# A weight ring of four whole pieces turned into a pool of sixteen half-piece cells

### What is the reference?

```python
def first_block(...):
    for i in range(2):
        z = rms_norm(h, norm_g[i]) @ w_in[i]        # 2048 x 14 chunks of 512 (and a tail)
        o_a, o_b, o_c = three mixers of the columns of z
        mixed = concatenate([o_a * silu(g_a), o_b * silu(g_b), o_c * silu(g_c)])
        h = h + mixed @ w_o[i]                      # 4 chunks
        h = h + (p[i] @ w_ple[i]) * sigmoid(h @ w_pg[i])   # 4 chunks
    return rms_norm(h, final_g)

def _layer(x, ctx, c, c_ctx, ...):                  # second part, one layer
    sh1, sc1, gt1, sh2, sc2, gt2 = split((silu(c) @ w_ada + b_ada), 6)
    ...
```

### Which lines change?

The ring and the buffer of high parts become one pool of 16 cells of half a piece (128 x 1024 f32, 512 KB). In the layers, cells 0 to 9 take the loads, in turn, and hold the low parts; cells 10 to 15 take the high parts, in turn. Weights and modulation pieces are loaded by halves, and each half is given back when its second block is used, by a count that TensorE or VectorE raises (`half_done`). A load waits for the half ten before it, a conversion for the weight half six before it. After the layers the pool is used as the old two buffers; the key loads then wait for the last half in their cells (`left_by`).

```diff
+RAW, HIGH = 10, 6
+HALF = PIECE // 2
...
+            for half in range(2):
+                w_at[l, q, half] = (len(halves), n_split)
+                halves.append((CHUNK0[f"{name}{l}"] + (ORD[c] if name == "in" else c), j, half))
+                n_split += 1
...
+def left_by(cell):
+
+    if cell < RAW:
+        return RING_DONE[max(i for i in range(len(RING)) if i % RAW == cell)]
+    return RING_DONE[W_HALF[max(w for w in range(RING_SPLIT) if w % HIGH == cell - RAW)]]
...
-        ring, ring_r = two_views("ring", [P, PIECES, PIECE])
-        high_plain, high = two_views("high", [P, PIECES, PIECE])
+        pool_f, pool_r = two_views("pool", [P, RAW + HIGH, HALF])
+        ring, ring_r = (v[:, 0:2 * PIECES, :].rearrange("p (b i) n -> p b (i n)", i=2) for v in (pool_f, pool_r))
+        high_plain, high = (v[:, 2 * PIECES:, :].rearrange("p (b i) n -> p b (i n)", i=2) for v in (pool_f, pool_r))
...
-            for c, j, b, u in RING:
-                if u >= 1:
-                    sp.wait_ge(piece_used[b], u)
-                sp.dma_start(ring[:, b, :], t["stream"][c, j]).then_inc(piece_full[b], 16)
+            for i, (c, j, half) in enumerate(RING):
+                if i >= RAW:
+                    who, count = RING_DONE[i - RAW]
+                    sp.wait_ge(half_done[who], count)
+                sp.dma_start(pool_f[:, i % RAW, :], t["stream"][c, j, :, HALVES[half]]).then_inc(half_full[i % RAW], 16)
             def load_key(m, j):
 
                 b, n_ = key_piece(m, j)
-                sp.wait_ge(piece_used[b], RING_USED + n_)
+                if n_:
+                    sp.wait_ge(piece_used[b], n_)
+                else:
+                    for i in range(2):
+                        who, count = left_by(2 * b + i)
+                        sp.wait_ge(half_done[who], count)
                 sp.dma_start(ring[:, b, :], t["stream"][KEYS0 + m, j]).then_inc(piece_full[b], 16)
...
             # TensorE, products(l, q, blocks)
             for kk in blocks:
                 k = PIECE_KT * j + kk
-                w = weights(b, kk * CHUNK, CHUNK)
+                w = layer_weights(l, q, kk)
                 if kk % 2 == 0:
-                    pe.wait_ge(piece_low[b], 2 * n_ + kk // 2 + 1)
+                    pe.wait_ge(half_low, W_AT[l, q, kk // 2][1] + 1)
...
-                if kk == PIECE_KT - 1:
-                    mm.then_inc(piece_used[b], 1)
+                if kk % 2:
+                    mm.then_inc(half_done["pe"], 1)
...
             # ScalarE, split(l, q)
-            b, u, n_ = W_AT[l, q]
-            sc.wait_ge(piece_full[b], 16 * (u + 1))
-            for half in HALVES:
-                sc.copy(high[:, b, half], ring[:, b, half]).then_inc(piece_high[b], 1)
+            for half in range(2):
+                i, w = W_AT[l, q, half]
+                sc.wait_ge(half_full[i % RAW], 16 * (i // RAW + 1))
+                if w >= HIGH:
+                    sc.wait_ge(half_done["pe"], RING_DONE[W_HALF[w - HIGH]][1])
+                sc.copy(pool_r[:, RAW + w % HIGH, :], pool_f[:, i % RAW, :]).then_inc(half_high, 1)
```

More of the change, by code:

```diff
@@ L125, in ada_chunk, with parts_of @@
     return 4 * l + n - 3 if ada_both(a) else 8 + 8 * l + (n if n < 3 else n - 4)
+RAW, HIGH = 10, 6
+HALF = PIECE // 2
+def parts_of(q):
+    if q == OUT_SLOT + 4:
+        return [(q, (0, 1)), (q + 1, (0, 1))]
+    if q == OUT_SLOT + 5:
+        return [(q - 1, (2, 3)), (q, (2, 3))]
+    return [(q, range(PIECE_KT))]
 def layer_order():
-    pieces, w_at, a_at = [], {}, {}
-    used, split = [0] * PIECES, [0] * PIECES
+    halves, w_at, a_at = [], {}, {}
+    n_split = 0
     for l in range(DEPTH):
@@ L139, in layer_order @@
             for n, slots in enumerate(ADA_SLOTS):
                 for part, slot in enumerate(slots):
[L141 to L150, removed]
+                    for half in range(2) if slot == q else ():
+                        a_at[l * ADA_LAYER + n, part, half] = len(halves)
+                        halves.append((ADA0 + ada_chunk(l * ADA_LAYER + n), part, half))
@@ new lines, in layer_order @@
+    done = {}
+    n_pe = n_dve = 0
+    for l in range(DEPTH):
+        for q in range(SLOTS):
+            for p, blocks in parts_of(q):
+                for half in range(2):
+                    if 2 * half in blocks:
+                        n_pe += 1
+                        done[w_at[l, p, half][0]] = ("pe", n_pe)
+            for n, slots in enumerate(ADA_SLOTS):
+                for part, slot in enumerate(slots):
+                    for half in range(2) if slot == q else ():
+                        a = l * ADA_LAYER + n
+                        if ada_both(a):
+                            n_pe += 1
+                            done[a_at[a, part, half]] = ("pe", n_pe)
+                        else:
+                            n_dve += 1
+                            done[a_at[a, part, half]] = ("dve", n_dve)
@@ new lines, in layer_order, with piece_done @@
+    assert len(done) == len(halves)
+    return halves, w_at, a_at, [done[i] for i in range(len(halves))], n_split
+RING, W_AT, A_AT, RING_DONE, RING_SPLIT = layer_order()
+W_HALF = [W_AT[l, q, half][0] for l in range(DEPTH) for q in range(SLOTS) for half in range(2)]
+def piece_done(l, q):
+    return max(RING_DONE[W_AT[l, q, half][0]][1] for half in range(2))
+def left_by(cell):
+    if cell < RAW:
+        return RING_DONE[max(i for i in range(len(RING)) if i % RAW == cell)]
+    return RING_DONE[W_HALF[max(w for w in range(RING_SPLIT) if w % HIGH == cell - RAW)]]
@@ L204, in build_program @@
         piece_full = [sem(f"piece_full{j}") for j in range(PIECES)]
-        piece_high = [sem(f"piece_high{j}") for j in range(PIECES)]
-        piece_low = [sem(f"piece_low{j}") for j in range(PIECES)]
         piece_used = [sem(f"piece_used{j}") for j in range(PIECES)]
+        half_full = [sem(f"half_full{r}") for r in range(RAW)]
+        half_high = sem("half_high")
+        half_low = sem("half_low")
+        half_done = {"pe": sem("half_done_pe"), "dve": sem("half_done_dve")}
         evac = [sem(f"evac{i}") for i in range(2)]
@@ L251, in weights, with layer_weights @@
             return high[:, j, c0:c0 + n], ring_r[:, j, c0:c0 + n]
+        def layer_weights(l, q, kk):
+            i, w = W_AT[l, q, kk // 2]
+            c0 = kk % 2 * CHUNK
+            return pool_r[:, RAW + w % HIGH, c0:c0 + CHUNK], pool_r[:, i % RAW, c0:c0 + CHUNK]
         def product(pe, out, lhs, rhs, start, stop):
@@ L266, in split_act, with key_split @@
             b, n_ = key_piece(m, j)
-            sc.wait_ge(piece_full[b], 16 * (RING_USED + n_ + 1))
-            for half in HALVES:
-                sc.copy(high[:, b, half], ring[:, b, half]).then_inc(piece_high[b], 1)
+            sc.wait_ge(piece_full[b], 16 * (n_ + 1))
+            for i, half in enumerate(HALVES):
+                if m == 0:
+                    who, count = left_by(2 * PIECES + 2 * b + i)
+                    sc.wait_ge(half_done[who], count)
+                sc.copy(high[:, b, half], ring[:, b, half]).then_inc(half_high, 1)
+        def key_split(m, j):
+            return RING_SPLIT + 2 * (PIECES * m + j)
         def split_dve(dve, m, j):
@@ L274, in split_dve @@
             for i, half in enumerate(HALVES):
-                dve.wait_ge(piece_high[b], 2 * (RING_SPLIT[b] + n_) + i + 1)
-                dve.tensor_tensor(ring_r[:, b, half], ring[:, b, half], high[:, b, half], ALU.subtract).then_inc(piece_low[b], 1)
+                dve.wait_ge(half_high, key_split(m, j) + i + 1)
+                dve.tensor_tensor(ring_r[:, b, half], ring[:, b, half], high[:, b, half], ALU.subtract).then_inc(half_low, 1)
         def ada_pe(pe, a, j):
-            b, u = A_AT[a, j]
             if a >= 1 and j == 0:
@@ L283, in ada_pe @@
                 pe.wait_ge(ada_done, a)
-            pe.wait_ge(piece_full[b], 16 * (u + 1))
             for q in range(PIECE_KT):
+                i = A_AT[a, j, q // 2]
+                if q % 2 == 0:
+                    pe.wait_ge(half_full[i % RAW], 16 * (i // RAW + 1))
                 k = PIECE_KT * j + q
                 mm = pe.matmul(ps[32 * q:32 * q + 2, 7, :], cols[:, C_SILU + 2 * k:C_SILU + 2 * k + 2],
-                               ring[:, b, q * CHUNK:(q + 1) * CHUNK], start=(j == 0), stop=(j == 3), tile_position=(0, 32 * q))
-            mm.then_inc(piece_used[b], 1)
+                               pool_f[:, i % RAW, q % 2 * CHUNK:(q % 2 + 1) * CHUNK], start=(j == 0), stop=(j == 3), tile_position=(0, 32 * q))
+                if q % 2:
+                    mm.then_inc(half_done["pe"], 1)
         def ada_sum(dve, a, j):
-            b, u = A_AT[a, j]
             if j == 0 and a >= 1:
                 dve.wait_ge(ada_turned, a)
-            dve.wait_ge(piece_full[b], 16 * (u + 1))
             for q in range(PIECE_KT):
-                w, by = ring[:, b, q * CHUNK:(q + 1) * CHUNK], col(C_SILU + 2 * (PIECE_KT * j + q))
+                i = A_AT[a, j, q // 2]
```

(60 more changed lines are left out.)

### Where does the old version spend its time?

The page is one execution under the profiler, slowest core; times in us unless marked ns, Lnnn a source line. Parts: engine busy times, 40 slices in busy tenths (PEclk is TensorE's granted clock), DMA queues, the critical chain, the costliest instruction groups (busy, mean ns, idle before and its releaser), DMA issues. The chain is left out here.

```text
span 2092.9 us, 23241 instructions; the slowest of 8 cores (2043.5 to 2092.9 us)
## 1 busy us (share of the span) xinstructions
PE 1796.7 (86%) x9345; PEld 1296.0 (62%) x9345; DVE 1135.0 (54%) x2079; ACT 696.5 (33%) x1141; POOL 108.3 (5%) x132
## 2 busy tenths in 40 slices
PE   6999999999789998999999988999987966554544
PEld 5778777778667777777778767777863441131111
DVE  4565366667566757646658657785133430055333
ACT  4232434545334433244546333463031210011001
POOL 0000000000000000000000000001000000013321
PEclk8878889999899999999999999999997986665555
DMA  5863346767677687445776777753699999989998
GB/s 172 270 228 141 129 152 231 241 236 247 221 247 256 225 279 267 166 158 200 244 254 225 241 260 249 261 207 121 224 312 345 339 335 345 339 264 262 340 339 285
DMA packets 74810, 515.82 MB, mean 246 GB/s; under 512 B 8688, under 2 KB 9088, under 8 KB 14544
## 3 DMA queue, kind: packets, MB, share of 16 engines
q1 hardware_dynamic: 59696, 422.44, 58.0%
q0 software_dynamic: 15008, 91.91, 13.7%
HBM read 511.95 MB, written 2.36 MB: 246 GB/s over the span
## 5 line engine op out<-in xcount | busy, mean ns | idle before, releaser
L2149 DVE TENSOR_TENSOR ring_r<-ring,high_r 128x1024 fp32r<-128x1024 f32 x352 | 415.1, 1221 | 259.4 <-ACT high_r L1674 257.4
L1674 ACT CAST high_r<-ring 128x1024 fp32r<-128x1024 f32 x352 | 351.4, 1049 | 458.8 <-DMA ring<-in_stream_dram 458.3
L255 PE MATMUL ps<-high_r,h_r 128*128 128x512 f32 x1056 | 445.0, 421 | 26.7 <-DVE ring_r L2149 26.3
L256 PE MATMUL ps<-ring_r,h_r 128*128 128x512 f32 x1056 | 428.0, 405 | 0.0
L257 PE MATMUL ps<-high_r,act_r 128*128 128x512 f32 x1024 | 415.3, 406 | 0.0
L255 PEld LDWEIGHTS ps<-high_r,h_r 128*128 128x128 f32 x1056 | 208.7, 198 | 106.8 <-issue 40.0
L256 PEld LDWEIGHTS ps<-ring_r,h_r 128*128 128x128 f32 x1056 | 209.1, 198 | 40.8 <-issue 1.3
L257 PEld LDWEIGHTS ps<-high_r,act_r 128*128 128x128 f32 x1024 | 202.6, 198 | 43.9
L302 DVE SCALAR_TENSOR_TENSOR wsmall<-ring,cols,wsmall 128x512 f32<-128x512 f32 x240 | 180.3, 751 | 49.7 <-DMA ring<-in_stream_dram 42.7
L255 PE MATMUL ps<-high_r,z_r 128*128 128x512 f32 x320 | 133.9, 418 | 18.2 <-DVE ring_r L2149 18.0
L257 PE MATMUL ps<-high_r,z_r 128*128 128x512 f32 x352 | 139.9, 397 | 0.0
(11 more groups left out here) (509 smaller groups left out, 2383.2 us busy)
## 6 DMA issues: line engine op xcount, KB each, us to landing
ring<-in_stream_dram SPq DMA_DIRECT2D x340, 1024.0 KB, 6.8
high<-in_stream_dram SPq DMA_DIRECT2D x60, 1024.0 KB, 20.9
r<-in_w_ple_dram POOLq DMA_DIRECT2D x8, 512.0 KB, 7.6
act<-in_w_uq_dram POOLq DMA_DIRECT2D x6, 576.0 KB, 11.7
act<-in_w_ukv_dram POOLq DMA_DIRECT2D x4, 768.0 KB, 9.7
act<-in_x_dram SPq DMA_DIRECT2D x4, 512.0 KB, 11.9
act<-in_x_dram POOLq DMA_DIRECT2D x4, 512.0 KB, 8.3
first_layer<-act POOLq DMA_DIRECT2D x1, 2048.0 KB, 11.7
```

What stands on the lines that cost most here:

```text
L255: pe.matmul(out, lhs[0], rhs[0], start=start, stop=False)
L256: pe.matmul(out, lhs[0], rhs[1], start=False, stop=False)
L1674: sc.copy(high[:, b, half], ring[:, b, half]).then_inc(piece_high[b], 1)
L2149: dve.tensor_tensor(ring_r[:, b, half], ring[:, b, half], high[:, b, half], ALU.subtract).then_inc(piece_low[b], 1)
```

### How fast was the old version?

| | |
|---|---|
| time, median of 3 runs | 2118.48 us (2071.76 to 2203.22) |
| profiled execution, span of the slowest core | 2092.9 us |
| spans of the eight cores | 2043.5 to 2092.9 us |
| PE busy | 1796.7 us (86%) |
| DVE busy | 1135.0 us (54%) |
| ACT busy | 696.5 us (33%) |
| transfers | 515.82 MB, mean 246 GB/s |
| granted TensorE clock, mean of the slowest core | 0.873 |

### What happened to the run time?

Run time went down by 2.7%.

The changed kernel took 2019.24 us (median of 4 runs, 2017.79 to 2150.67), beside 2095.12 us (2068.28 to 2203.22) for the kernel before. Some runs of most kernels here, among them runs in the median that the prediction started from, were disturbed by a lower TensorE clock on a die, and every ratio leaves those out. The ratio is 0.9733, 95% interval 0.9696 to 0.9771: 2.7% faster, about 55 us.

The account below looks back on a forecast made before the run. The prediction took TensorE's idle time in the layers, not the transfers, as what could be won: 40 of 61 us of waits, less about 4 us at the passage, about 36 us (1.7%) less, giving 2080 us, from 2030 to 2130.

Parts of the forecast that it names:

- TensorE's waits for the weights: In the two layers: TensorE's idle time, not the transfers, can be won; 60.9 us in 26 waits for VectorE's low part.
- where the ring runs dry: In the layers: four pieces cover 11 to 22 us, so loads come late where modulation weights are dense.
- the round of a cell: Load 6.8 us, split 1.05 + 1.22, use 5.5, in all 14.6 us; halves cut use to 2.8 and load somewhat.
- one piece deeper: In the layers: the pool holds five pieces instead of four; with halves, this should end all but the longest waits.
- 40 of the 61 us of waits: In the layers: 40 us won, not all 61, as 96 modulation pieces still compete for transfers and other waits stay.
- the ceiling: In the layers: TensorE's direct waits for the low part, 61 us, as the most that could be won.
- The passage to the second part: Behind the layers: last halves lie in cells 0 to 3, so key piece 1 comes about 4 us late.
- only shifts: The last part, with its transfers at a share of 0.95, only moves in time.
- Smaller packets: All eight cores: twice the packets at half size slow transfers, passage costs more; 2165 us; slower by over 2%: 0.07.
- 2080 us, within 2% as the likeliest: Whole kernel: 2080 us; within 2% 0.56, faster by over 2% 0.37, slower by over 2% 0.07.

### Why was the prediction partly right, and where it failed?

The main cause of the outcome is the fifth piece of load depth, not the halves. With loads and give-back by whole pieces, but five pieces deep instead of four, the kernel took 0.972 of the time before (0.9698 to 0.9741), as much off as the whole change (0.9733). The same kernel with four pieces took 0.9999 (0.9965 to 1.0033); these two differ in the number of load pieces alone, and TensorE's waits for low parts on one core were 19.0 us with five and 59.5 us with four.

- *That TensorE's waits for the weights are what can be won, and that they come where the ring runs dry.* Right. On core 5 they fell from 61.6 to 27.0 us. Cut into eight equal parts of 22 weight pieces, the layers gained in the six where products follow closely (12.4 us in the fourth, 13.4 in the eighth) and nothing in the two with most of the attention work between the products, 170.9 us in both kernels. The prediction placed the dry stretches where modulation pieces are dense. By these parts that isn't so: each has twelve modulation pieces, and before the change core 5 waited 8.2 to 13.0 us in each of the six and 0.2 us and nothing in the two. What sets the two apart is TensorE's other work: 343 other matmuls in each, 112 to 181 in the rest.
- *That halves shorten the round of a cell, by the use (5.5 to 2.8 us) and by the load, and that the pool is one piece deeper.* Both were named and put in one term. At a depth of four, halves alone bring the last product of the layers from 1367.6 us to 1336.3 us, about half of the gain, with a ratio of 0.9879 (0.9807 to 0.9951). But at a depth of five pieces they bring nothing: last product at 1303.4 us with whole pieces, 1307.1 us with halves. The two are remedies for the same wait and don't add up. The part of the step that said the load gets shorter was wrong: half a piece landed in 7.5 us where a whole one took 6.8 in the kernel before, and at one depth, on core 5, in 7.3 us (6.2 in a repeat) against 6.7 at five pieces deep and in 6.4 against 6.3 at four.
- *40 of the 61 us of waits are won.* For the waits themselves this was near: on core 5, 34.6 us were won. But the layers there shortened by 55.4 us, and by 60.5 us in the median of the cores. The step that failed is the ceiling: it took the direct waits for all there was to win. Most of the rest is clock: a stall can be followed by a stretch at the lower of the two clock levels, 1.2 instead of 2.4 GHz. In the trace of before TensorE stood for 5.73 us until 509.09 us, and the clock records show the half level from 507.9 to 514.7 us; within a group the matmuls then start 0.427 us apart, not 0.229. Over the layers the half level held on core 5 for 68.3 us before and 30.7 us after. If TensorE works all through, 37.6 us less of it is worth up to 18.8 us, which with other small waits leaves some 4 us that I have not placed.

Of these 37.6 us, 20.5 lie in the first 60 us, where the half level held for 13.7 to 27.3 us on the cores of the kernel before and for 3.4 to 23.9 us after; that part of core 5's gain may be chance. Behind the first 60 us the medians of the eight cores were 51.2 us at the half level before and 18.8 us after, and with whole pieces 46.1 us four deep and 12.0 us five deep, so the slow stretches go with the waits. By these medians they were worth up to 16 us.

The matmul behind that stall, and the first ones at the higher level again, on core 5 before:

```profile
509.09 0.76 PE L255 MATMUL ps<-high_r,z_r 128*128 128x512 f32 x1 [5.73 <-DVE ring_r L2149]
...
513.49 0.63 PE L256 MATMUL ps<-ring_r,z_r 128*128 128x512 f32 x1
513.91 0.63 PE L257 MATMUL ps<-high_r,z_r 128*128 128x512 f32 x1
...
514.73 0.39 PE L256 MATMUL ps<-ring_r,z_r 128*128 128x512 f32 x1
514.96 0.39 PE L257 MATMUL ps<-high_r,z_r 128*128 128x512 f32 x1
```

The granted clock (PEclk) in the 120 us ahead of it and over the 20 us with that stall; the row behind has another, of 1.93 us:

```profile
core 5: us, PE busy (x) PEld busy (x) DVE busy (x) ACT busy (x) POOL busy (x), PEclk, DMA share, GB/s
380.00:500.00 120.00, 119.44 (x600) 96.21 (x599) 88.00 (x162) 58.77 (x85) 2.16 (x3) 1.00 0.67 239
500.00:520.00 20.00, 14.27 (x51) 11.09 (x50) 10.01 (x11) 5.98 (x6) 0.71 (x1) 0.83 0.67 238
520.00:540.00 20.00, 18.07 (x80) 14.52 (x79) 11.79 (x16) 6.85 (x8) 0.00 (x0) 0.91 0.76 265
```

The Trainium skill has this as a rule, in "TensorE: Matmul & The Clock Gate", Part 1: the array's clock drops to half after it has stood idle, and comes back with activity. The trace agrees: 0.83 granted in the window with the stall, 1.00 in the 120 us ahead of it. By that rule a stall of the ring is to be priced with the slow stretch behind it.

- *The passage to the second part costs about 4 us.* Right in its mechanism, about half of the size. The last halves lie in cells 0 to 3, so the first key loads wait for the layers' end; the stretch from the last product of the layers to the end grew from 691.2 to 701.8 us, and to 697.9 us with whole pieces five deep. With the load cells numbered from four on, nothing else changed, the stretch was 693.1 us and the kernel took 0.9697 of the time before (0.9676 to 0.9719). TensorE itself waited only 3.0 us for the first key split, on core 5. The prediction said that the last part, with its transfers at a share of 0.95, "only shifts". The figures fit another reading: with the shift 2.5 MB more were moved in the 140 us around the passage, which would take 8 us behind it, at 316 GB/s. This is worked out, not shown by a run of its own.
- *Smaller packets may slow the transfers of all cores, and make it slower.* This did not come about. The cost itself is real: in the mean 8 KB packets took an engine 366 ns, 4 KB packets 214 to 229 ns, and the share over the layers rose from 0.65 to 0.83. But in the mean it stayed below full, so TensorE saw little of it; last products 3.7 us apart, with halves and without at five pieces deep, are within the spread of the cores.

The Trainium skill, "DMA: Bandwidth & Descriptors", section "Bandwidth", advises transfers of at least 1 MiB for three quarters of the peak or more. The trace agrees in direction: at a depth of five, whole pieces of 1 MB moved 240 GB/s with a share of 0.69, halves 238 GB/s with 0.83.

- *2080 us, within 2% as the likeliest.* The result was 2019.24 us, and 2.7% by the ratio. Two things made the miss: the start was a median of 2118.48 us, where the same kernel later had medians of 2070.74 and 2063.47 us, and the gain was put at 36 us where it was about 50 to 55. Of the terms, the clock was left out (up to 16 us) and the passage was 4 us where it was 7 to 9; the second miss hid part of the first.

What stays open: how much the halves save at a depth of four is known only within wide bounds, as the cores of the two kernels with halves at that depth differ by 30 and 51 us at the last product, in one of them in part through a clock of 0.81 that two cores had until about 290 us.

### What carries over to other kernels?

When a ring of buffers runs dry in bursts, try its depth first, and by whole pieces: here the memory moved from a second store that had more than it needed (high parts, four pieces to three) to the loads gave the whole gain, and finer cells on top gave nothing but busier DMA engines. Price a stall of TensorE by the idle time and by the slow clock behind it. When a ring's length changes, look at which cell the last item falls into: if the next stage begins with that cell, its first load waits for the last use.

### What did the runs show of the hardware that was not expected?

- A load of 512 KB, in rows of 4 KB, landed about as late as one of 1 MB in rows of 8 KB: on core 5 in 7.3 us (6.2 in a repeat) and 6.7 us in the median at a depth of five pieces, in 6.4 and 6.3 us at four.
- A row of half the size took an engine half the time in the median (159 ns against 309 ns, loads of the ring on all cores between 100 and 1250 us), but some 0.6 of it in the mean (214 to 229 ns against 363 to 374 ns, kernels after and before). The difference lies in a tail of slow rows, a tenth of them above 361 and 463 ns.
- Some cores hold a clock of 0.81 for some 235 to 260 us though TensorE is busy nearly all the time (196 of 200 us from 100 to 300 us): two cores of the kernel before, between 75 and 342 us, and two of the kernel with halves at a depth of four and eight high cells, between 56 and 291 us. On the first two the last product came at 1389.7 and 1401.4 us, on the other six of the same run at 1354.6 to 1372.8 us. What starts it is not shown by these runs.
